# Half of the output projection moved between the page products of a two-layer float32 block

## The edit

Tiles 0 to 3 of the output projection are computed while samples 4 to 7 are being processed: after every second page product of such a sample one matmul of the tile, or two, is issued (`OUT_AT`). They accumulate in PSUM bank 1, so for these samples the page transposes use bank 0 alone. `w_out` arrives in four pairs of tiles (`out_pair`), the first into ring slot 2 during the input projection and the second into `TM`; for that the latents of sample 3 move to `U`, and those of sample 7 are gathered later, when the values of sample 0 are out. VectorE adds tiles 0 to 2 at the start of samples 5 to 7; the squares of tiles 0 to 3 are computed by GpSimd. Tiles 4 to 7 are cut in two and remain after the samples.

Both gate tickets become one: the two products stand in different column groups of TensorE and are issued in turn. Before the samples, the keys of the end state are made before the last output gate is bounded and passed through the sigmoid (that gate is split in two parts), TensorE transposes the first two page groups before it computes the end state, and `mix`'s sample part and `spread` are done within sample 0. The masked query copy is replaced by a broadcast column of the identity.

```diff
-OUT_SLABS = [(0, 4), (4, 4)]
+OUT_SLABS = 2
+FIRST_OUT = DEC // 2
+OUT_AT = {3: (0, 1), 5: (1, 2), 7: (2, 4), 9: (4, 5), 11: (5, 6), 13: (6, 7), 15: (7, 8)}
...
+            out += [(n, "gate", 0)]
...
-            if b in (0, 6, 7):
-                return cut(U, {0: 0, 6: n, 7: 2 * n}[b], PAGES, KVL)
-            return cut(ring[:, {1: 1, 2: 2, 3: 2, 4: 0, 5: 0}[b], :], {1: 0, 2: 0, 3: n, 4: 0, 5: n}[b], PAGES, KVL)
+            if b in (0, 3, 6, 7):
+                return cut(U, {0: 0, 3: n, 6: 2 * n, 7: 0}[b], PAGES, KVL)
+            return cut(ring[:, {1: 1, 2: 2, 4: 0, 5: 0}[b], :], {1: 0, 2: 0, 4: 0, 5: n}[b], PAGES, KVL)
...
-            buf, at = ((U, 0), (ring[:, 1, :], 0), (U, 6144), (ring[:, 1, :], 2048))[b // 2]
+            buf, at = ((ring[:, 2, :], 0), (ring[:, 1, :], 0), (U, 6144), (ring[:, 1, :], 2048))[b // 2]
             return cut(buf, at + b % 2 * NPAT * GW, NPAT, GW)
+
+        out_w = [cut(buf, at, KC, GW) for buf, at in ((ring[:, 2, :], 2048), (TM[:, 2, :], 0), (slot0, 0), (slot0, 2048))]
...
+        def page_bank(b, c):
+
+            return c % 2 if b < FIRST_OUT else 0
+
+        def out_bank(m):
+
+            return 1 if m < FIRST_OUT else m % 2
...
+                sp.wait_ge(sem("w_in_out"), l * NTK + tk(S_DG, 0))
+                sp.dma_start(out_w[0], w_out[:, :, 0:GW]).then_inc(loaded[SLOT_OF[FFN_SLABS + len(SLABS)]], 16)
...
-                for b in range(3):
+                for b in range(2):
                     window_keys(b)
-                sp.wait_ge(sem("values_out"), l * DEC + 1)
-                window_values(0, 2)
-                window_keys(3)
+                sp.wait_ge(sem("q_spread_copied"), (l + 1) * 5)
+                out_pair(1)
+                window_keys(2)
                 sp.wait_ge(sem("values_out"), l * DEC + 2)
                 window_values(2, 4)
+                window_keys(3)
+                sp.wait_ge(sem("values_out"), l * DEC + 3)
+                window_values(0, 2)
                 window_keys(4)
                 window_keys(5)
-                sp.wait_ge(sem("values_out"), l * DEC + 4)
-                out_slab(0)
                 window_keys(6)
+                sp.wait_ge(sem("values_out"), l * DEC + 5)
+                out_pair(2)
                 sp.wait_ge(sem("kr_turned"), l * DEC + (KR_RING[-1] + 1))
                 window_values(6, DEC)
                 window_keys(7)
                 sp.wait_ge(sem("window_products"), (l + 1) * DEC)
                 window_values(4, 6)
                 sp.wait_ge(sem("values_out"), l * DEC + 6)
-                out_slab(1)
+                out_pair(3)
...
-                for b in range(4, DEC):
+                for b in range(3, DEC - 1):
                     gather_latents(b)
                 gather_rotary(DEC - 1)
+                pool.wait_ge(sem("values_out"), l * DEC + 1)
+                settled(pool)
+                gather_latents(DEC - 1)
...
+                for m in range(FIRST_OUT):
+                    pool.wait_ge(sem("stream_added"), l * (3 * KC) + (KC + m + 1 + CREDIT))
+                    settled(pool)
+                    pool.drain()
+                    last = pool.tensor_tensor(sqp[:, T] if m else ssum[:, T], x_T[:, m, T], x_T[:, m, T], MUL)
+                    if m:
+                        pool.drain()
+                        last = pool.tensor_tensor(ssum[:, T], ssum[:, T], sqp[:, T], ADD)
+                last.then_inc(sem("squares_pooled"), 1)
...
                 copy_out(l, tk(S_DG, 0), tk(S_DG, 2))
-                output_gates(l, 1)
                 end_keys(l)
...
                 copy_pages(0, 0)
+                last_gate(l, 0)
                 for b in range(DEC):
                     for c in range(4):
                         if c == 2 and 0 < b < DEC - 1:
...
                             copy_pages(b, c + 1)
                         elif b + 1 < DEC:
                             copy_pages(b + 1, 0)
-                        if c == 2:
-                            act.wait_ge(sem("kr_turned"), l * DEC + (b + 1))
-                            act.copy(krT, bank(2, P, 4 * P)).then_inc(sem("kr_copied"), 1)
+                        if c == 2 and b:
+                            copy_rotary(b)
                         for g in range(4 * c, 4 * c + 4, 2):
                             n = (l * DEC + b) * PAGES + g
                             act.wait_ge(sem("page_out"), n + 2)
...
                             act.copy(num[:, b % 2, g * H:g * H + 2 * H].rearrange("p (k h) -> p k h", k=2),
                                      page_pairs[g // 2 % 2][:, :, u:u + H]).then_inc(sem("page_taken"), 2)
                         if b == 0 and c == 0:
+                            last_gate(l, 1)
+                        if b == 0 and c == 1:
                             copy_mixed(l)
+                        if b == 0 and c == 2:
+                            copy_rotary(0)
...
+                        if b == 0 and g == 4:
+                            sample_gates(l)
+                        if b == 0 and g == 8:
+                            spread(l)
...
+                        if g == 0 and b > FIRST_OUT:
+                            out_added(l, b - FIRST_OUT - 1)
...
                 latent_scores(l, DEC - 1)
+                latent_top(l, DEC - 1)
                 window_shift(l)
-                latent_top(l, DEC - 1)
                 context(l, DEC - 3)
                 latent_sum(l, DEC - 2)
+                latent_shift(l, DEC - 1)
                 window_sum(l)
+                out_added(l, 3)
                 take_values(l, DEC - 2)
-                out_added(l, 0)
-                latent_shift(l, DEC - 1)
                 state_heads(l)
-                out_added(l, 1)
                 context(l, DEC - 2)
                 latent_sum(l, DEC - 1)
                 window_probs(l)
                 state_gates(l)
-                out_added(l, 2)
                 take_values(l, DEC - 1)
-                out_added(l, 3)
                 out_added(l, 4)
...
-                dve.scalar_tensor_tensor(x_T[:, m, T], bank(m % 2, P, SEQ), 1.0, x_T[:, m, T], MUL, ADD)\
+                dve.scalar_tensor_tensor(x_T[:, m, T], bank(out_bank(m), P, SEQ), 1.0, x_T[:, m, T], MUL, ADD)\
                     .then_inc(sem("stream_added"), 1)
-                dve.drain()
-                dve.tensor_tensor(sqx[:, T] if m else ssum[:, T], x_T[:, m, T], x_T[:, m, T], MUL)
-                if m:
+                if m >= FIRST_OUT:
+                    dve.drain()
+                    dve.tensor_tensor(sqx[:, T], x_T[:, m, T], x_T[:, m, T], MUL)
+                    if m == FIRST_OUT:
+                        dve.wait_ge(sem("squares_pooled"), l + 1)
...
+                            for j in range(2):
+                                last = pe.matmul(tile[32 * j:32 * j + H, 0:NT], W[:, c, GW + j * H:GW + j * H + H], h_T[:, c, :],
+                                                 start=(c == 0), stop=(c == KC - 1))
...
-                    if b:
+                    if b >= FIRST_OUT:
+                        pe.wait_ge(sem("lat_copied"), (l * DEC + b) * 4 + c)
+                    elif b:
                         pe.wait_ge(sem("lat_copied"), (l * DEC + b) * 4 + (c - 1))
                     elif c >= 2:
                         pe.wait_ge(sem("lat_copied"), l * (DEC * 4) + (c - 1))
                     for g in range(4):
-                        last = turn(bank(c % 2, P, 4, P)[:, g, :], lat(b)[:, 4 * c + g, :], P)
+                        last = turn(bank(page_bank(b, c), P, 4, P)[:, g, :], lat(b)[:, 4 * c + g, :], P)
...
+                pe.wait_ge(sem("w_in_copied"), (l + 1) * NTK)
                 turn_pages(0, 0)
+                turn_pages(0, 1)
+                end_state(l)
                 for b in range(DEC):
                     for c in range(4):
-                        if c < 3:
+                        if c == 3 and b + 1 < DEC:
+                            turn_pages(b + 1, 0)
+                        if c < 3 and (b or c):
                             turn_pages(b, c + 1)
-                        elif b + 1 < DEC:
-                            turn_pages(b + 1, 0)
-                        if c == 2:
-                            if b:
-                                pe.wait_ge(sem("kr_taken"), l * DEC + b)
-                            else:
-                                pe.wait_ge(sem("mixed_turned"), (l + 1) * 4)
-                            for j in range(4):
-                                last = turn(bank(2, P, 4, P)[:, j, :], kr(b)[:, j * P:(j + 1) * P], P)
-                            last.then_inc(sem("kr_turned"), 1)
+                        if c == 2 and b:
+                            turn_rotary(b)
...
+                            if b >= FIRST_OUT and g in OUT_AT:
+                                out_tile(l, b - FIRST_OUT, *OUT_AT[g])
+                        if b == 0 and c == 1:
                             turn_mixed(l)
+                        if b == 0 and c == 2:
```

(136 more changed lines are left out.)

44 lines of the change are left out of this document (22 added, 22 removed).

## The computation

```python
def _token_mixer(h, pos, lp, lb, cache, page_table):
    ... = jnp.split(h @ lp['w_in'], cuts, axis=-1)
    # a: latent attention; a sample attends to 16 pages of 128 cached latents
    lat_all = jnp.concatenate([cache['lat'][page_table].reshape(N, -1, A_KV_LORA), lat], axis=1)
    kn = _rmsnorm(jnp.einsum('ntc,chd->nthd', lat_all, w_uk), lp['a_gkn'])
    o_a = _mla_attend(qn, qr, kn, kr_all, lat_all, w_uv, ...)
    # b: dilated window attention; c: gated matrix memory; d: gated linear recurrence
    o_c = (_rmsnorm(hc, lp['c_gout']) * jax.nn.sigmoid(c_o)).reshape(N, T, -1)
    o_d = (_rmsnorm(od, lp['d_gout']) * jax.nn.silu(d_g)).reshape(N, T, -1)
    y = jnp.concatenate([o_a, o_b, o_c, o_d], axis=-1) @ lp['w_out']      # 1024 x 1024
    return y, new_states

xp = xp + 0.5 * _swiglu(xp, ...)
xp = xp + yp                      # yp: the mixer's output
xp = xp + 0.5 * _swiglu(xp, ...)  # and the same for the samples xs
```

## Where the time went without the edit

| | |
|---|---|
| three timed runs | 1714.0, 1714.39, 1714.81 us |
| profiled execution, its own time | 1715.91 us |
| its span in the trace | 1714.0 us, 25,548 instructions |
| TensorE matmul busy | 1630.7 us (95%) |
| VectorE busy | 760.4 us (44%) |
| ScalarE busy | 331.5 us (19%) |
| GpSimd busy | 211.5 us (12%) |
| mean granted TensorE clock | 0.978 of full speed |
| page products (line 2197) | 512 instructions, 134.7 us |
| output projection (line 2255) | 256 instructions, 61.5 us |

### Profiler output for the unedited kernel

The page is one execution under the profiler, slowest core; times in us unless marked ns, Lnnn a source line. Parts: engine busy times, 40 slices in busy tenths (PEclk is TensorE's granted clock), DMA queues, the critical chain, the costliest instruction groups (busy, mean ns, idle before and its releaser), DMA issues.

```text
span 1714.0 us, 25548 instructions
## 1 busy us (share of the span) xinstructions
PE 1630.7 (95%) x9152; PEld 1330.9 (78%) x9152; DVE 760.4 (44%) x1438; ACT 331.5 (19%) x896; POOL 211.5 (12%) x265
## 2 busy tenths in 40 slices
PE   6999999999898999999999999999998889999998
PEld 5888885767767778888878888766687777788887
DVE  4444211667558734442134441138565785344411
ACT  1000001333565300000000000023346551000000
POOL 2000000232435000000000000002314440000000
PEclk9999999999899999999999999999998999999999
DMA  8877452322354458785487765332217353777662
GB/s 290 294 242 244 129 176 91 112 61 78 116 160 146 120 172 294 248 281 136 118 287 260 246 213 146 123 134 87 80 34 224 105 142 118 229 262 245 217 161 63
DMA packets 234789, 295.14 MB, mean 172 GB/s; under 512 B 10216, under 2 KB 215320, under 8 KB 230968
## 3 DMA queue, kind: packets, MB, share of 16 engines
q1 hardware_dynamic: 224480, 196.32, 38.3%
q0 software_dynamic: 8608, 95.79, 16.2%
q10 hardware_dynamic: 1592, 1.61, 0.3%
HBM read 287.43 MB, written 73.33 MB: 210 GB/s over the span
## 4 chain that ended last, share of the span: by engine, by line
PE 84%; DVE 6%; ACT 3%; DVEq 3%; issue 2%; DMA 1%; ACTq 1%
PE bank L1801 37%; PE bank L1818 18%; PE bank L1841 7%; PE bank L2197 4%; PE bank L2255 4%; PE bank L1771 3%; PE bank L1847 2%; PE bank L1995 2%; DVE decs L1494 1%; DVEq L1658 1%; PE bank L1837 1%; DMA cst<-in_constants 1%; ACT TM L1010 1%; PE bank L2075 0%; PE bank L1945 0%
## 5 line engine op out<-in xcount | busy, mean ns | idle before, releaser
L1801 PE MATMUL bank<-h_T,ring 128*128 128x264 f32 x2816 | 635.1, 389 | 8.9 <-DVE h_T L1112 8.9
L1801 PEld LDWEIGHTS bank<-h_T,ring 128*128 128x128 f32 x2816 | 539.9, 192 | 104.4 <-DVE h_T L1112 10.9
L1818 PE MATMUL bank<-act_T,ring 128*128 128x264 f32 x1408 | 313.9, 386 | 0.0
L1818 PEld LDWEIGHTS bank<-act_T,ring 128*128 128x128 f32 x1408 | 267.5, 190 | 45.8
L1119 DVE TENSOR_SCALAR sg<-sg 128x264 f32<-128x264 f32 x88 | 26.3, 298 | 349.2 <-ACT sg L710 349.2
L1121 DVE RECIPROCAL sg<-sg 128x264 f32<-128x264 f32 x88 | 158.7, 1803 | 6.5
L1841 PE MATMUL bank<-ring,h_T 128*128 128x256 f32 (+2 forms) x512 | 156.1, 460 | 3.2 <-DVE h_T L1112 3.2
L710 ACT ACTIVATE sg<-bank 128x264 f32<-128x264 f32 x88 | 34.4, 391 | 605.3 <-PE bank L1801 605.3
L1841 PEld LDWEIGHTS bank<-ring,h_T 128*128 128x128 f32 x512 | 98.0, 196 | 51.6 <-issue 38.2
L2197 PE MATMUL bank<-wuk,TM 128*128 128x260 f32 x512 | 134.7, 409 | 0.0
L1132 DVE SCALAR_TENSOR_TENSOR x_T<-bank,x_T 128x264 f32<-128x264 f32 x32 | 13.8, 432 | 259.4 <-PE bank L1818 259.4
(11 more groups left out here) (427 smaller groups left out, 1499.8 us busy)
## 6 DMA issues: line engine op xcount, KB each, us to landing
ring<-in_w_gate SPq DMA_DIRECT2D x44, 1024.0 KB, 7.7
ring<-in_w_up SPq DMA_DIRECT2D x44, 1024.0 KB, 10.0
ring<-in_w_down SPq DMA_DIRECT2D x64, 704.0 KB, 6.5
out_s_swa_k<-in_cache_swa_k POOLq DMA_DIRECT2D x16, 2047.0 KB, 9.9
out_s_swa_v<-in_cache_swa_v POOLq DMA_DIRECT2D x16, 2047.0 KB, 15.1
ring<-in_w_in SPq DMA_DIRECT2D x16, 1024.0 KB, 6.5
ring<-in_w_in SPq DMA_DIRECT2D x16, 512.0 KB, 4.5
ring<-in_w_out SPq DMA_DIRECT2D x8, 1024.0 KB, 7.4
```

The lines of the kernel that those rows point to most:

```text
L1801: last = pe.matmul(bank(2 * q + g, P, NT), w[:, g, c, q * P:(q + 1) * P], h_T[:, c, :], start=(c == 0), stop=(c == KC - 1))
L1818: last = pe.matmul(bank(4 + m % 2, P, NT), w[:, c, :], act_T[:, c, :], start=(c == 0), stop=(c == FT - 1))
```

## A guess before measuring

TensorE sets the end, though VectorE paces samples 5 to 7. Per layer 6 + 4 + 1 + 3 = 14 us, 28 us for two layers, 1714.4 - 28 = 1686 us; predicted 1687 us, 1675 to 1702 us in 8 of 10 cases.

## Measured

New time over old: 0.9841, so faster.

The changed kernel takes 1687.88 us (median of 4 runs, 1685.8 to 1690.75), against 1714.6 us for the kernel before beside it. The ratio is 0.9841 with a 95% interval of 0.982 to 0.9861, which is 27 us less with 24 to 31 us inside the interval. The prediction was 1687 us.

What follows compares the result with a forecast made beforehand.

Steps and rivals of the forecast that it cites:

- The head: Ahead of the samples TensorE waits 4.7 us per layer for end-state keys: 4 us back, plus 1 us from the clock.
- The gate ticket: Two gate products side by side: one ticket of eight matmuls, 3.46 us, nearly vanishes, 3 us per layer.
- The tiles: 14.2 us of tiles per layer into samples' idle TensorE time; samples grow 4, new waits 4, net 6 us.
- the order of loads and gathers: Among the smaller moves, latents of samples 3 and 7 gathered later: counted as nothing.
- The other side: Sample 3's latents late, page groups 4 to 7 wait for ScalarE: samples grow 18 us per layer, about 1722 us; slower 0.05.

## Review

### Why the prediction was right, and where its terms were not

**The cause of the 27 us.** The largest part is the head of the sample stage: TensorE no longer waits there for ScalarE's end keys, 4.7 us per layer, and no longer runs at half clock behind that wait, 4.1 us. Three parts add up, each by runs. On the kernel before, the new order at the head alone, with the small moves around it, brought 12.7 us (ratio 0.9926, 0.9907 to 0.9944); one ticket for both gates on top of it 5.1 us more (0.9896, 0.9877 to 0.9916); the four output tiles among the page products, with the moved loads that they need, the last 9.4 us (0.9841, 0.982 to 0.9861). The head is nearly half. Taken away from the changed kernel one at a time, the parts cost 14, 8 and 11 us, in the same order of parts; these are 33 us together and not 27, which is within what such differences are known to. Added, the share of the head is known to some 3 us and those of gate ticket and tiles to some 5 us each (the two intervals of a difference taken together), taken away each to 5 or 6 us, the total to 3.5 us.

**The head: predicted 5 us per layer, measured 6 to 7 by time and 8.3 to 8.8 in its own stretch.** The prediction took the wait of 4.7 us for ScalarE's end keys, gave 4 us of it back, and 1 us for the clock. The wait went wholly, and the clock was mis-sized. In the kernel before, TensorE's instructions were these (the number in brackets is the wait and what ended it):

```profile
453.23 3.67 PE L2034 MATMUL bank<-TM,ring 128*128 128x64 f32 x16 [4.73 <-ACT ring L885]
456.69 1.91 PE L1771 MATMUL bank<-cst,U 128*128 128x128 f32 x8
458.43 3.79 PE L2197 MATMUL bank<-wuk,TM 128*128 128x260 f32 x8
```

and after the change, with no wait:

```profile
447.73 1.09 PE L1836 MATMUL bank<-cst,U 128*128 128x128 f32 x8
448.87 2.00 PE L2100 MATMUL bank<-TM,ring 128*128 128x64 f32 x16
450.70 1.97 PE L2272 MATMUL bank<-wuk,TM 128*128 128x260 f32 x8
```

The same work took 3.67, 1.91 and 3.79 us behind the wait and takes 2.00, 1.09 and 1.97 us without it. Over the head TensorE's busy time fell from 17.8 to 13.7 us with 95 instructions in both: 4.1 us of clock beside 4.7 us of wait. The granted clock was 0.50 (1.2 GHz) right behind the wait and is 1.00 (2.4 GHz) now; the same 4 us of both kernels, the kernel before first:

```profile
456.00:460.00 4.00, 4.00 (x17) 3.49 (x17) 2.99 (x4) 1.17 (x2) 3.32 (x5) 0.50 1.00 411
...
456.00:460.00 4.00, 4.00 (x25) 3.54 (x24) 3.55 (x8) 4.00 (x12) 3.73 (x8) 1.00 0.67 237
```

The Trainium skill (TensorE: Matmul & The Clock Gate, Part 1, "What's actually happening") names 1.2 and 2.4 GHz as the two levels and the lower one as that of an idle engine. These rows agree; the last part of this document has a fall that doesn't. What a wait costs was thus nearly double its length. Part of it was given back to the clock elsewhere: with the new head alone, samples 1 to 3 ran at 0.96 instead of 1.00 and took 1.7 us more in each layer.

**The gate ticket: predicted 3 us per layer, measured 2.6 by adding it and 4 by taking it away.** Two products in two column groups ran in the 3.73 us of one. With two tickets the next level's wait for VectorE was 0.70 us, with one it was 2.05 us, so a part of the time saved became waiting. The size was right within what the runs can tell.

**The tiles: predicted 6 us per layer net, measured 4.7 by adding them and 5.4 by taking them away, but not for the reason given.** The prediction let samples 4 to 7 grow by 4 us and the tail lose 14.2 - 4 = 10.2 us. Against the kernel with head and ticket alone, the samples grew by 10.1 and 9.4 us (63.5 to 73.6, 65.2 to 74.6) and the tail lost 11.7 and 10.2 us (48.7 to 37.1, 48.7 to 38.4). So the length of the tail was judged rightly, and the step that failed is that idle time of TensorE would take up the tiles: of 14.2 us of work some 4.5 us were absorbed, and the exchange itself nets about 1 us per layer. TensorE was idle for 8.7 us in those samples of layer 0 without the tiles (about 11 us had been estimated) and still is for 6.8 us with them. Its idle time lies at hand-overs from VectorE: without the tiles all 8.7 us are such waits; with them 2.9 us of these are left, and 3.8 us are a new wait, for VectorE's addition of the tile before. That the rest of the growth comes from work between the products delaying what VectorE is to do next is argued, not shown. Beginning each tile two products later removed that wait and shortened samples 4 to 7 by 3.3 and 3.9 us, but the kernel (ratio 0.9822, 0.9789 to 0.9854) isn't told apart from the changed one (0.9841): in layer 0 TensorE then waited 3.4 us in the tail for weights, of which the fourth pair was counted with the third.

In the traces the rest of this part's gain lies in samples 1 to 3, where no tile runs: they took 44.7 and 48.0 us without this part and 42.4 and 43.6 us with it. Two things are seen there.

First, sample 3 took 14.7 or 14.8 us in every layer traced with the loads of before, and 12.3 to 13.6 us in every one with the changed loads; with the tiles put back it was 12.7 and 12.9 us, so that is the order of loads and gathers, not the tiles. The prediction counted it as nothing. Nearly all of it is one wait of TensorE for VectorE (the kernel before: TensorE, VectorE and GpSimd):

```profile
508.32 0.66 PE L1771 MATMUL bank<-cst,ring 128*128 128x128 f32 x4 [1.73 <-DVE decs L1463]
...
506.92 1.06 DVE L1460 TENSOR_TENSOR decs<-decs 128x64 f32<-128x64 f32 x1
...
506.80 1.09 POOL L507 TENSOR_TENSOR act_T<-act_T,jq 128x512 f32<-128x512 f32 x1
```

Ahead of that wait two short VectorE operations took 0.93 and 1.06 us while GpSimd ran its own, and each ended within 0.1 us of one of GpSimd's. With the changed loads and the tiles put back GpSimd begins these later, behind the late gather, and the same two took 0.16 and 0.22 us. But it is no net gain: samples 4 to 7 of that kernel are 1.5 and 2.1 us longer than with the loads of before, and by time the two are alike (ratios 0.9904 and 0.9896). So the loads alone bring nothing that can be measured.

Second, without this part sample 2 of layer 1 took 19.5 instead of 16.2 us at a clock that fell to 0.50 with TensorE busy. Whether the clock falls there less often because of the change, or by chance in the profiled executions, stays open; so does how much of the 9.4 us is clock. Over the whole execution the changed kernel ran at 0.984 to 0.985 in its four runs, and the one with head and ticket alone at 0.976 to 0.980; 0.007 of 1690 us is 12 us, of the size of this part's gain.

**The other side.** The prediction's way to a slower kernel was latents of sample 3 arriving late and every page group waiting for ScalarE's copy out of the single bank. Neither came: between 503 and 577 us TensorE's waits in the changed kernel are those on the added tile (3.8 us) and on VectorE's copy of the values (2.9 us) alone.

**In sum**, 28 us were predicted as 12 for the tiles, 10 for the head and 6 for the ticket; the runs gave 9.4, 12.7 and 5.1. The total was met since an underrated clock at the head made up for an overrated absorption by the samples. That the sum came within 1 us is luck: each share is known to 3 to 5 us only, and the share of the tiles has the right size though the exchange that it was to come from nets about 1 us per layer in the traces.

### What to carry to other kernels

A wait of a few us ahead of dense matmuls costs more than its length when the granted clock falls behind it (here 4.7 us of wait and 4.1 us of clock), and so the busy time behind a wait should be compared with that of the same instructions elsewhere. Idle time of an engine that takes its instructions in order isn't free room: look which hand-over each piece of it belongs to, since work put there can bring a wait of its own (here 3.8 us for the addition of the tile before). And when two kernels differ by less than a per cent, a stage table of one profiled execution each can credit the wrong part; adding the parts one by one, timed, corrected it here.

### What was not expected of the hardware

The granted clock of TensorE fell to 0.50 for some 7 us while the engine had been and stayed busy (2.00 of 2.00 us in each window from 472 to 482 us, with the tiles put back), and sample 2 took 19.5 instead of 16.2 us by it. The same instructions ran at 1.00 in the changed kernel. It was seen in sample 2 in one or both layers of four of the six experiments' traces, all with the new head, and in neither layer with the old head, before or put back; but the changed kernel and the one with the tiles begun later have the new head too and don't show it. What sets it off wasn't found.

Short VectorE operations also took several times as long beside GpSimd's work: the same operation on 128x64 elements took 1.06 us at 506.92 us of the kernel before, with GpSimd busy, and 0.22 us at 496.13 us of the kernel with the tiles put back, with GpSimd idle.
